# A fixed number of constant products on TensorE in five waits of a hybrid decoder trunk

### What is the reference?

```
def reference(x, ...):
    for i in range(2):
        h = rms_norm(x, norm_mix[i])
        if i % 2 == 0:
            x = x + diff_attention(h, attn_w_in, ...)        # w_in 1024 x 3072
            h = rms_norm(x, norm_ffn[i])
            x = x + swiglu(h, ffn_w_gate, ffn_w_up, ffn_w_down)   # 1024 x 3584
        else:
            x = x + ssd_mixer(h, ssd_w_in, ...)              # dt = softplus(h @ w_dt + bias), conv, scan
            h = rms_norm(x, norm_ffn[i])
            x = x + moe_swiglu(h, router, w_gate, w_up, w_down)   # 8 experts, top 2
    return x

def swiglu(h, w_gate, w_up, w_down):
    return (silu(h @ w_gate) * (h @ w_up)) @ w_down
```

### Which lines change?

A helper `keep_warm` multiplies the identity by 512 columns of the constants into bank 7, a given number of times. Nothing reads the result. It claims the bank like any other user and releases it itself. It is called with 6 products ahead of the first projection, 3 behind the second norm's mean products, 5 behind the third's, 2 ahead of the gather and 2 between the gather and the first list.

```diff
         B.plan(("ms", 0), 4)
+        B.plan(("warm", 0), 7, "PE")
...
+        B.plan(("warm", 1), 7, "PE")
         B.plan(("ms", 1), 4)
...
+        B.plan(("warm", 2), 7, "PE")
         B.plan(("ms", 2), 4), B.plan("dt", 5), B.plan("acs", 6)
...
-        B.plan("logits", 0), B.plan("rank", 1), B.plan("list0", 7)
+        B.plan("logits", 0), B.plan("rank", 1)
+        for n in (4, 5):
+            B.plan(("warm", n), 7, "PE")
+        B.plan("list0", 7)
...
+            def keep_warm(n, products):
+
+                B.claim(pe, ("warm", n))
+                for _ in range(products):
+                    last = mm(bank[7][:, :], C("ident"), cst[:, 0:512], True, True)
+                B.release(last, ("warm", n))
+
...
             B.finish(mm(bank[3][0:HEADS, 0:NDIST], relb[:, :], onehot[:, :], True, True), "ubias")
+            keep_warm(0, 6)
             for t in range(6):
...
             mean_square(1)
+            keep_warm(1, 3)
...
             mean_square(2)
+            keep_warm(2, 5)
             pe.wait_ge(in_dt, 48)
...
             def gather_first():
 
+                keep_warm(4, 2)
                 pe.wait_ge(place_ready, 1)
...
             pe.wait_ge(table_ready, 1)
+            keep_warm(5, 2)
             B.claim(pe, "list0")
             B.finish(slot_list(), "list0")
```

### What did one profiled run look like?

How to read it: one execution, slowest core, us unless ns; L and a number is a source line. 1 busy time by engine, 2 the same in 40 slices (tenths; PEclk the granted TensorE clock), 3 DMA queues, 4 the chain that set the end, 5 groups by cost and what they waited for, 6 DMA issues and landing times.

```text
span 1664.3 us, 25077 instructions
## 1 busy us (share of the span) xinstructions
PE 1591.2 (96%) x9182; PEld 1274.3 (77%) x9182; DVE 1275.7 (77%) x1522; ACT 1090.2 (66%) x1287; POOL 49.3 (3%) x40
## 2 busy tenths in 40 slices
PE   6988899999899989899999999999999999999997
PEld 6957899999798989677677677676776776776775
DVE  4456554544488784699999999999999999998996
ACT  4555444343365463577877877877777877878775
POOL 0000000000001100000000000000000000000000
PEclk8989999999899999899999999999999999999999
DMA  7422355454244218699999999999999999999990
GB/s 277 153 101 88 125 198 182 173 202 153 102 154 151 102 54 329 230 368 377 354 387 380 353 382 381 355 382 378 359 383 377 360 383 361 376 382 356 380 340 11
DMA packets 187916, 455.11 MB, mean 273 GB/s; under 512 B 4008, under 2 KB 4378, under 8 KB 187850
## 3 DMA queue, kind: packets, MB, share of 16 engines
q1 hardware_dynamic: 184384, 443.56, 72.8%
q0 software_dynamic: 2784, 9.65, 2.2%
q10 hardware_dynamic: 682, 0.99, 0.2%
HBM read 448.93 MB, written 5.26 MB: 273 GB/s over the span
## 4 chain that ended last, share of the span: by engine, by line
issue 54%; PE 37%; DVE 4%; ACT 2%; POOL 2%; DMA 0%; DVEq 0%; POOLq 0%; ACTq 0%
PE bank L613 36%; POOL out L579 1%; POOL mem L587 1%; DMA mem<-x 0%; DVE mem L1433 0%; DVE mem L1362 0%; DVE split_mem L1394 0%; POOL mem L560 0%; ACT mem L1085 0%; DVE mem L1517 0%; ACT split_mem L1045 0%; DVE mem L1586 0%; DVE split_mem L1399 0%; DVE mem L1549 0%; PE bank L636 0%
## 5 line engine op out<-in xcount | busy, mean ns | idle before, releaser
L613 PE MATMUL bank<-split_mem 128*128 128x256 f32 (+1 forms) x8064 | 1460.0, 342 | 21.8 <-DVE split_mem L1378 9.9
L613 PEld LDWEIGHTS bank<-split_mem 128*128 128x128 f32 (+1 forms) x8064 | 1145.6, 178 | 304.6 <-issue 16.5
L1774 DVE TENSOR_TENSOR split_mem<-mem,split_mem 128x1024 fp32r<-128x1024 f32 x672 | 814.5, 1223 | 84.3 <-ACT split_mem L1306 73.4
L1306 ACT CAST split_mem<-mem 128x1024 fp32r<-128x1024 f32 x672 | 706.1, 1052 | 204.1 <-PE bank L613 203.4
L1394 DVE TENSOR_TENSOR split_mem<-mem,split_mem 128x1024 fp32r<-128x1024 f32 x172 | 210.5, 1230 | 196.8 <-ACT split_mem L1045 196.7
L1045 ACT CAST split_mem<-mem 128x1024 fp32r<-128x1024 f32 x172 | 179.7, 1048 | 222.2 <-PE bank L613 222.0
L613 PE MATMUL bank<-mem 128*64 128x128 f32 (+7 forms) x376 | 50.5, 335 | 9.1 <-DVE mem L1362 5.6
L613 PEld LDWEIGHTS bank<-mem 128*64 128x64 f32 (+2 forms) x376 | 41.4, 195 | 14.5 <-issue 12.4
L613 PE MATMUL bank<-mem,cst 128*128 128x256 f32 (+2 forms) x134 | 38.1, 428 | 9.5 <-ACT mem L1024 4.6
L1781 DVE TENSOR_TENSOR mem<-mem,bank 96x512 f32<-96x512 f32 x56 | 37.8, 676 | 0.0
L613 PEld LDWEIGHTS bank<-mem,cst 128*128 128x128 f32 x134 | 24.1, 190 | 16.4 <-issue 14.1
(11 more groups left out here) (168 smaller groups left out, 441.6 us busy)
## 6 DMA issues: line engine op xcount, KB each, us to landing
mem<-moe_w_gate SPq DMA_DIRECT2D x56, 2048.0 KB, 8.7
mem<-moe_w_up SPq DMA_DIRECT2D x56, 2048.0 KB, 8.6
mem<-moe_w_down SPq DMA_DIRECT2D x56, 2048.0 KB, 8.9
mem<-ssd_w_in SPq DMA_DIRECT2D x10, 2048.0 KB, 7.9
mem<-ffn_w_gate SPq DMA_DIRECT2D x7, 2048.0 KB, 7.9
mem<-ffn_w_up SPq DMA_DIRECT2D x7, 2048.0 KB, 7.8
mem<-ffn_w_down SPq DMA_DIRECT2D x7, 2048.0 KB, 7.9
mem<-attn_w_in SPq DMA_DIRECT2D x6, 2048.0 KB, 8.6
```

The lines of the kernel that those rows point to most:

```text
L613: return nc.tensor.matmul(o, lhsT, rhs, start=start, stop=stop, skip_group_check=shared)
L1306: nc.scalar.copy(wsplit[:, EXPERT_BUFFER[n % EXPERT_SPLITS], 0, :].rearrange("p (k n) -> p k n", n=w.shape[2]), quarter(w, q)).then_inc(w_ ...
L1774: tt_(lo, quarter(w, q), hi.bitcast(F32), ALU.subtract).then_inc(w_lo, 1)
```

### How long did it take before?

| what | value |
|---|---|
| time, median of 3 runs | 1667.61 us (1666.57 to 1667.98) |
| the profiled execution's own time | 1666.12 us |
| its span | 1664.3 us |
| TensorE busy | 1591.2 us (96%) |
| VectorE busy | 1275.7 us (77%) |
| ScalarE busy | 1090.2 us (66%) |

### Did it help?

New time over old: 0.9952, so close to no change.

The changed kernel takes 1661.24 us (median of 7 runs, 1654.97 to 1663.55) against 1667.61 us before (1665.13 to 1668.59). The ratio is 0.9952, with a 95% interval of 0.9933 to 0.9971: about half a per cent faster. The ratios in this text are estimated from all executions of both kernels and are not the quotients of the two medians. The kernel before moves by 3.3 us between its lowest and highest of 31 runs there, the changed one by 10.7 us: the gain is sure, its size differs from one execution to the next.

The account below looks back on a forecast made before the run. The prediction took TensorE to bound the kernel around each of the five places. Its terms, 2.4 + 1.7 + 2 + 1 = 7.1 us back, gave 1660.5 us, range 1656.0 to 1664.2.

Parts of the forecast that it names:

- First projection: Wait ahead of the first projection: six products fill 6.38 us, the clock should hold, about 2.4 us back.
- Second norm: Wait at the second norm: three products, 2.8 us in 3.52 us; the 39 products behind give 1.7 us back.
- Third norm: Wait at the third norm: five products; ideally 4.6 us back, about 2 us as step-size products lose the clock again.
- Experts' entry: Gather and list before the experts: gather could take 3.8 us, list delayed 1.9 us, experts may start slow; about 1 us.
- The opposite way that the forecast named: Clock falls anyway, four entry products cost 1.9 us each before gather and list, step-size products lose it: 1666 us.
- The sum: Whole kernel: 2.4 + 1.7 + 2 + 1 = 7.1 us back, giving about 1660.5 us.

### Why was the prediction right, and which of its steps were off?

**The main cause.** TensorE's clock no longer falls behind the waits ahead of the first projection and at the second norm, and at the third norm it falls only during or behind the step-size products. The kernel with the 6, 3 and 5 products in these three waits alone took 1658.0 us against 1666.55 us, a ratio of 0.9964 (0.9950 to 0.9979); with one product in each of the same waits it took 1666.45 us and the clock was 0.50 to 0.70 again behind them; with the four products at the experts' entry alone it took 1665.83 us, 0.9991 (0.9981 to 1.0001). The full change took 1661.24 us, and 1657.31 us when it was measured again.

**First projection, forecast 2.4 us back: right.** The six products took 5.42 us of a wait of 6.38 us, the clock behind it was 1.00 instead of 0.50, and the first 144 products took 17.50 instead of 20.04 us: 2.5 us. TensorE runs back to back from there to the attention, so nothing absorbed it. What the forecast left out is that the attention has waits of its own. In the first trace of the change 2.3 of the 2.5 us were gone by the second norm: one product of 512 columns near the attention's end took 1.92 instead of 1.02 us, and the clock was 0.52 as the output projection began, between 142 and 144 us, where it had been 1.00, which cost 1.2 us; in the fastest execution traced, the clock there was 1.00 and all of it stayed (142.67 us from the first projection to the second norm, against 145.21).

**Second norm, forecast 1.7 us back: right, a little less.** The first 39 products took 4.91 us at a clock of 1.00 instead of 6.40 us at 0.53 and rising: 1.5 us. From this norm to the next the first trace has 254.94 us instead of 256.60; the other 0.2 us came from the SwiGLU's last tile (13.09 us for 96 products against 13.26). Traces in which that tile kept its clock (11.8 us) had 253.6 us: there the tile gave 1.5 us more, which the forecast did not have.

**Third norm, forecast 4.6 us ideally and about 2 us with the clock lost again: the right mechanism.** The small step-size products (32 records, that is 16 float32 products, which the forecast called 32) ran at full clock at first (4.28 us, in other executions 3.73 us, against 7.01), the clock fell to 0.50 during or just behind them although TensorE was busy, and the 96 products of the projection behind took 13.1 to 14.0 us, as slow as the 13.37 us before. Up to the end of those 96 products it gained 2.1 us where the clock fell during the step sizes and 3.5 us where they kept it; in the latter traces the SSD's output products then lost the clock behind a wait of 2.80 us, which they had not done before, and 1.1 us with it. From this norm to the next 2.1 to 2.5 us were left. Filling the wait bought the work next to it; what followed these small products started slow as before.

**Experts' entry, forecast 1 us back: wrong as a number.** It is no single number. In the first trace the clock was already lost in the logits, the two products ahead of the gather took 3.51 us at 0.50, the first expert product came 2.5 us later than before in its stretch, and the loop behind it returned only 1.1 us: a loss of 1.4 us. In the fastest execution traced the clock fell to 0.50 behind the logits but was back at 1.00 as the added products began, the gather took 3.81 instead of 6.43 us, and the clock held through the 3 us wait behind the list, where the forecast had it fall again: the entry gained 0.3 us and the loop of the experts 2.8 us, 3.1 us together. The kernel with the three other waits filled and nothing at the entry gained 1.0 us in the same stretches, so not all of that is due to the products there. The opposite way that the forecast named, products that run at half clock in front of the gather, is what happened in the first trace for the first two of the four.

**The sum, 7.1 us, 1660.5 us.** The measured gain is 6.4 us (1667.61 less 1661.24), and 9.2 us in the second measurement; both medians, 1661.24 and 1657.31 us, lie within 1656.0 to 1664.2. That is partly luck. Terms that the sum left out work against each other: the attention's loss of up to 2.3 us, the SwiGLU's last tile with a gain of 0.2 to 1.5 us, the SSD's output with a loss of up to 1.1 us, and an entry between a loss of 1.4 us and a gain of 3.1 us. The range was narrower than single executions, which ran from 1654.61 to 1665.32 us: of the ten in the second measurement four lay below it and three above it.

The traces of one program differ in where the clock falls. The Trainium skill, "TensorE: Matmul & The Clock Gate", in Part 1 on the clock gate, calls the number of slow products run-variable, since the gate's look at the engine is not tied to the kernel's start. The traces agree that it varies: the same 16 logits products (32 records) took 3.71 us in one execution of the changed kernel and 4.52 us in another.

**What stays open.** The executions of about 1665 us of the changed kernel, three in ten in the second measurement, were not traced. Their mean granted clock was 0.984 to 0.985, against 0.990 to 0.991 in the four between 1654.61 and 1655.45 us and 0.979 to 0.980 before the change, so TensorE's clock was lower in them, but which waits lose it is not shown. Whether the entry's products gain on the average isn't settled either: alone their interval reaches from a gain of 0.19% to a loss of 0.01%, and the full change's interval overlaps that of the three dense waits.

### What carries over to other kernels?

A short wait of TensorE can cost more behind it than in it: look at the granted clock just behind each wait, and price the slow work there as the gain of filling the wait. What gained here was to fill it nearly to its end with products of 512 columns that nothing reads and that end before the awaited data comes; one product in a wait of 3.5 to 6.4 us gained nothing, and numbers between were not run. Where the clock is already low as the filling begins, the products take nearly twice as long (3.51 us for two instead of 1.96) and can push the work behind them, so compare several traces before such a place is called a gain or a loss.

### What did the runs show of the hardware that was not expected?

A wait of TensorE of the same length lost the clock in one execution and kept it in another of the same program: with 3.0 us behind the first list the first 3 us of expert products ran at 1.00 in one execution and at 0.70 in another, and with 2.47 us ahead of the SwiGLU's last tile the 96 products took 11.77 or 13.09 us. With it, a change that removes three losses which every trace without it showed made the kernel's time more scattered: 10.7 us between the lowest and the highest of ten runs (8.4 us with the three waits before the entry filled alone), where the kernel before had 3.3 us over 31.
